# An encoder block on eight cores: each expert dot in two 1024-column pieces, and the last two tiles gather u rows first, then v rows

### What is the reference?

```python
e = (i1[ci // 16] * 128 + i2[ci % 16])          # 16 experts for each of 8 heads and each token
g = jax.nn.softmax(sc, axis=-1)
u = expert_u[e]                                  # rows of 2048 floats
v = expert_v[e]
a = jax.nn.gelu(jnp.einsum('cd,chkd->chk', xc, u))
return jnp.einsum('chk,chkd->cd', g * a, v)
```

### Which lines change?

There are two edits.

**The dot in two pieces.** VectorE computes each dot as two instructions of 1024 columns, b = 0 and b = 1, into two columns of `dot`. `bx_ready` and `dot_done` now count pieces, two to a tile. TensorE may write the first two banks of `kv` for tile i as soon as the first piece of dot(i - 1) is done, and the last two banks after the second piece. ScalarE adds the two partial dots by giving the second one as the bias of the gelu. Each piece writes its own half of the scratch tile `junk`.

**The order of the last gathers.** Tiles 30 and 31 (SPLIT = 2) are both gathered in two pieces, in the order u of 30, u of 31, v of 30, v of 31. The v pieces have the semaphores `v_landed[0]` and `v_landed[1]`, and expert_sum(30) and expert_sum(31) each wait for theirs.

```diff
+TILES = WAVES * PAIRS
+SPLIT = 2
+WHOLE = TILES - SPLIT
...
-                if i < WAVES * PAIRS - 1:
+                if i < WHOLE:
                     pool.indirect_dma_start(uv_of(i)[:], None, a["experts"],
...
                 else:
-
-                    pool.wait_ge(ev["last_rows_ready"], 2)
-                    half_rows = a["experts"].rearrange("n (b d) -> (n b) d", b=2)
+                    if i == WHOLE:
+                        pool.wait_ge(ev["last_rows_ready"], 2)
                     pool.indirect_dma_start(uv_of(i)[:, 0:D], None, half_rows,
-                                            bass.IndirectOffsetOnAxis(ap=last_rows[:, 0:1], axis=0)) \
+                                            bass.IndirectOffsetOnAxis(ap=last_rows[:, 0, i - WHOLE:i - WHOLE + 1], axis=0)) \
                         .then_inc(uv_landed[i % UV_RING], 16)
-                    pool.indirect_dma_start(uv_of(i)[:, D:2 * D], None, half_rows,
-                                            bass.IndirectOffsetOnAxis(ap=last_rows[:, 1:2], axis=0)) \
-                        .then_inc(last_v_landed, 16)
+            for s in range(SPLIT):
+                pool.indirect_dma_start(uv_of(WHOLE + s)[:, D:2 * D], None, half_rows,
+                                        bass.IndirectOffsetOnAxis(ap=last_rows[:, 1, s:s + 1], axis=0)) \
+                    .then_inc(v_landed[s], 16)
...
-                act.wait_ge(ev["dot_done"], i + 1)
-                act.activation(act_t[:, i:i + 1], dot[:, i:i + 1], ACT.Gelu_apprx_tanh).then_inc(ev["gelu_ready"], 1)
+                act.wait_ge(ev["dot_done"], 2 * i + 2)
+                act.activation(act_t[:, i:i + 1], dot[:, i, 0:1], ACT.Gelu_apprx_tanh, bias=dot[:, i, 1:2]).then_inc(ev["gelu_ready"], 1)
...
-                if i:
-                    dve.wait_ge(ev["dot_done"], i)
-                wait_alone(dve, ev["bx_ready"], i + 1)
-                dve.tensor_tensor_reduce(junk[:], uv_of(i)[:, 0:D], kv[:], 1.0, 0.0,
-                                         ALU.mult, ALU.add, dot[:, i:i + 1]).then_inc(ev["dot_done"], 1)
+                for b in range(2):
+                    half = slice(b * D // 2, (b + 1) * D // 2)
+                    if i:
+                        dve.wait_ge(ev["dot_done"], 2 * i - 1 + b)
+                    wait_alone(dve, ev["bx_ready"], 2 * i + b + 1)
+                    dve.tensor_tensor_reduce(junk[:, half], uv_of(i)[:, half], kv[:, half], 1.0, 0.0,
+                                             ALU.mult, ALU.add, dot[:, i, b:b + 1]).then_inc(ev["dot_done"], 1)
...
-                if i:
-                    pe.wait_ge(ev["dot_done"], i)
...
                 for g in range(GROUPS):
+                    if i and g % 2 == 0:
+                        pe.wait_ge(ev["dot_done"], 2 * i - 1 + g // 2)
                     ins = pe.matmul(kv[:, g * GC:(g + 1) * GC], pair, xp[:, g * GC:(g + 1) * GC], start=True, stop=True)
-                ins.then_inc(ev["bx_ready"], 1)
+                    if g % 2:
+                        ins.then_inc(ev["bx_ready"], 1)
...
                 pe.wait_ge(ev["z_ready"], i + 1)
-                if i == WAVES * PAIRS - 1:
-                    pe.wait_ge(last_v_landed, 16)
+                if i >= WHOLE:
+                    pe.wait_ge(v_landed[i - WHOLE], 16)
```

More of the change, by code:

```diff
@@ L186, in block_kernel @@
         gate_t = place("gate_t", [P, WAVES, PAIRS, 2])
-        last_rows = place("last_rows", [P, 2], U32)
-        dot, act_t = place("dot", [P, WAVES * PAIRS]), place("act_t", [P, WAVES * PAIRS])
+        last_rows = place("last_rows", [P, 2, SPLIT], U32)
+        dot, act_t = place("dot", [P, TILES, 2]), place("act_t", [P, TILES])
         z = place("z", [P, Z_RING, 2 * OWN])
@@ L255, in block_kernel @@
         uv_landed = [sem(f"uv_landed{s}") for s in range(UV_RING)]
-        last_v_landed = sem("last_v_landed")
+        v_landed = [sem(f"v_landed{s}") for s in range(SPLIT)]
         hid_in = [sem(f"hid_in{n}") for n in range(4)]
@@ L368, in _ @@
             pool.wait_ge(ev["xp_pool"], 2 * GROUPS)
-            for i in range(WAVES * PAIRS):
+            half_rows = a["experts"].rearrange("n (b d) -> (n b) d", b=2)
+            for i in range(TILES):
                 wave, u = i // PAIRS, i % PAIRS
@@ L895, in take_experts @@
                     for half in range(2):
-                        dve.tensor_scalar(last_rows[:, half:half + 1], bank[:, PAIRS - 1:PAIRS], 2.0, float(half),
+                        dve.tensor_scalar(last_rows[:, half, :], bank[:, PAIRS - SPLIT:PAIRS], 2.0, float(half),
                                           ALU.mult, ALU.add).then_inc(ev["last_rows_ready"], 1)
```

### What does the profiler show before the change?

How to read it: one execution, slowest core, us unless ns; L and a number is a source line. 1 busy time by engine, 2 the same in 40 slices (tenths; PEclk the granted TensorE clock), 3 DMA queues, 4 the chain that set the end, 5 groups by cost and what they waited for, 6 DMA issues and landing times.

```text
span 634.8 us, 5905 instructions; the slowest of 8 cores (629.2 to 634.8 us)
## 1 busy us (share of the span) xinstructions
PE 437.2 (69%) x2418; PEld 195.9 (31%) x2418; DVE 216.7 (34%) x307; ACT 127.1 (20%) x222; POOL 55.7 (9%) x69
## 2 busy tenths in 40 slices
PE   1779984999998889666556565643756566565646
PEld 1445651656655555210000002222221212121211
DVE  3512321632348555420000002131843333434343
ACT  4312122332365455310000003001210000000000
POOL 1330000000000400000000003020121111111110
PEclk9989998899999989865656656575596556556565
DMA  8999999999999999999999999989999999999994
GB/s 223 308 313 334 327 331 332 336 333 331 333 338 342 337 331 336 338 342 336 332 333 343 336 332 338 336 275 310 341 332 336 335 328 332 330 338 335 336 336 150
DMA packets 26667, 205.71 MB, mean 324 GB/s; under 512 B 4240, under 2 KB 5136, under 8 KB 6032
## 3 DMA queue, kind: packets, MB, share of 16 engines
q1 hardware_dynamic: 21888, 138.23, 65.5%
q0 software_dynamic: 4752, 67.11, 31.7%
HBM read 205.06 MB, written 0.26 MB: 323 GB/s over the span
## 4 chain that ended last, share of the span: by engine, by line
DMA 60%; PE 25%; DVE 7%; SPq 4%; issue 2%; ACT 1%; POOL 0%; DVEq 0%; POOLq 0%
DMA w_slot<-in_weights 40%; DMA uv_slot<-in_experts,expert 19%; PE kv L981 9%; PE kv L986 4%; DVE junk L934 4%; PE kv L1261 2%; PE side L965 2%; PE mid L1271 2%; SPq L308 2%; PE mid L1001 2%; SPq L311 1%; PE kv L965 1%; ACT w_hi L426 1%; DVE w_lo L639 1%; PE kv L1214 1%
## 5 line engine op out<-in xcount | busy, mean ns | idle before, releaser
L639 DVE TENSOR_TENSOR w_lo<-w_slot,w_hi 128x1024 fp32r<-128x1024 f32 x64 | 77.1, 1235 | 121.6 <-ACT w_hi L426 121.6
L934 DVE CUSTOM_DVE_ANT_0 junk<-uv_slot,kv 128x2048 f32<-128x2048 f32 x32 | 73.2, 2286 | 125.1 <-DMA uv_slot<-in_experts,expert 98.6
L426 ACT ACTIVATE w_hi<-w_slot 128x1024 fp32r<-128x1024 f32 x64 | 65.4, 1052 | 129.5 <-DMA w_slot<-in_weights 128.0
L981 PE MATMUL kv<-w_hi,tok_hi 128*128 128x512 f32 (+1 forms) x192 | 66.0, 426 | 36.3 <-ACT w_hi L426 15.5
L981 PE MATMUL kv<-w_hi,tok_lo 128*128 128x512 f32 (+1 forms) x192 | 63.5, 414 | 0.0
L1271 PE MATMUL mid<-uv_slot,z 128*32 128x512 f32 x256 | 58.7, 1009 | 1.3 <-ACT z L617 1.3
L1261 PE MATMUL kv<-xp,sel_high 96*128 96x512 f32 x64 | 31.5, 639 | 40.4 <-DVE dot L934 40.4
L986 PE MATMUL kv<-w_lo,tok_hi 128*128 128x512 f32 (+1 forms) x192 | 56.7, 404 | 3.5 <-DVE w_lo L639 3.3
L981 PEld LDWEIGHTS kv<-w_hi,tok_hi 128*128 128x128 f32 (+1 forms) x192 | 34.2, 190 | 64.6 <-issue 46.9
L1261 PE MATMUL kv<-xp,sel_low 96*128 96x512 f32 x64 | 28.8, 593 | 33.1 <-DVE dot L934 33.1
L384 POOL DMA_INDIRECT uv_slot<-in_experts,expert x31 | 29.3, 946 | 175.8 <-PE mid L1271 136.6
(11 more groups left out here) (206 smaller groups left out, 264.0 us busy)
## 6 DMA issues: line engine op xcount, KB each, us to landing
w_slot<-in_weights SPq DMA_DIRECT2D x128, 1024.0 KB, 20.7
hid<-in_hid SPq DMA_DIRECT2D x4, 544.0 KB, 11.5
uv_slot<-in_experts,expert POOLq DMA_INDIRECT x31, 24.5
gain<-in_gain SPq DMA_DIRECT2D x1, 256.0 KB, 14.9
h_own<-in_h_own SPq DMA_DIRECT2D x1, 256.0 KB, 15.1
out_h<-out_sb SPq DMA_DIRECT2D x1, 256.0 KB, 2.1
rpb<-in_rpb SPq DMA_DIRECT2D x1, 224.0 KB, 15.0
alibi<-in_distance SPq DMA_DIRECT2D x1, 136.0 KB, 9.5
```

What stands on the lines that cost most here:

```text
L426: act.activation(w_hi[i % SPLITS][:], w_slot[n % RING][:, first:first + 1024], ACT.Copy).then_inc(ev["hi_ready"], 1)
L639: dve.tensor_tensor(w_lo[i % SPLITS][:], w_slot[n % RING][:, first:first + 1024], w_hi[i % SPLITS][:].bitcast(F32), ALU.subtract).then_inc ...
L934: dve.tensor_tensor_reduce(junk[:], uv_of(i)[:, 0:D], kv[:], 1.0, 0.0, ALU.mult, ALU.add, dot[:, i:i + 1]).then_inc(ev["dot_done"], 1)
L981: pe.matmul(kv[0:size, base + 512 * h:base + 512 * (h + 1)], tok[:, k, first:first + size], hi[:, 512 * h:512 * (h + 1)], start=k == 0 and ...
```

### How long did it take before?

| | us |
|---|---|
| median of 3 runs | 634.67 (634.6 to 637.95) |
| the profiled execution, its own time | 636.61 |
| its span, slowest core (core 5) | 634.8 |
| spans of the 8 cores | 629.2 to 634.8 |
| TensorE busy | 437.2 (69%) |
| VectorE busy | 216.7 (34%) |
| ScalarE busy | 127.1 (20%) |
| GpSimd busy | 55.7 (9%) |
| moved by DMA | 205.71 MB, mean 324 GB/s |

### What was predicted before the run?

DMA bytes bound the steady part, compute the end. Edit 1 counted 0 and the last gathers' order 1.8 us: 634.67 became 632.9 us on the median's scale, own range 632.0 to 633.4, wide range 630.8 to 635.6.

### Did it help?

The kernel needs nearly the same time, 0.42% less.

The changed kernel takes 633.75 us (median of 21 runs, 631.02 to 644.15), the kernel before 636.23 us (21 runs beside them). The ratio is 0.9958, 95% interval 0.9941 to 0.9974: 0.42% or 2.7 us faster, between 1.7 and 3.8 us. The forecast was 632.9 us, 1.8 us and 0.3% faster. The 1.8 us lie inside the measured interval of the gain. The median lies 0.85 us above the forecast: inside the wide range of 630.8 to 635.6 us, and above the forecast's own range of 632.0 to 633.4 us.

A forecast was written before the change was run, and what follows sets the result against it.

The forecast's parts named there:

- Bytes set the pace of the steady part: Expert stage: full DMA engines set the pace, 6.28 us for a tile of 2.097 MB at 334 GB/s.
- the rivals: Expert stage: slot round bounds (faster, 0.07), added VectorE instruction on the path (slower, 0.05), fixed cost per gather (0.05).
- The end is on the path: Last tiles: compute holds expert_sum(31) until 629.61 us on core 5, though its v rows landed at 627.75.
- Size: End of the kernel: expert_sum(31) starts 1.8 us earlier on core 5; 1.35 to 2.6 us across the cores considered.
- Edit 1, the dot in two pieces: nothing, and hidden: VectorE dots: added time is covered by 4.0 us waits for gathers, and earlier slots gain 0.
- Cost of the cut: VectorE: two dot pieces take 2.44 us against 2.287 for a whole dot, 0.15 us more per tile.
- The bias of the gelu: ScalarE gelu: adding the second partial dot as bias is taken as free, 0 to 0.05 us.
- the margin of z(31): Last tile: z(31) is ready 1.7 us before expert_sum(31) can start on its v rows.
- Slots free 0.9 us earlier: Expert stage: spread(i) ends about 0.9 us earlier, so expert_sum(i - 1) frees its slot that much earlier; gain counted as 0.
- A fixed cost for each gather: Rival, last tiles: one more gather costs 0.25 us by the rows or 2.0 by the page; no change, chance 0.05.
- The end shifts: Rival, last tiles: v of 30 and 31 land together, sums run one after the other, 1.98 us more; chance 0.15.

The follow-up runs named there:

- e8: Both edits plus three spare TensorE matmuls after each expert_sum from tile 23 on, three ahead of expert_sum(30), one ahead of expert_sum(31); ratio to the kernel before 0.9982.
- e10: Against e8, two spare matmuls instead of three ahead of expert_sum(30) and none ahead of expert_sum(31); ratio to the kernel before the change 0.9950.

### Why was the prediction right, and where it was not?

- **Bytes set the pace of the steady part**: shown. Each against the nearest kernel of its own chip, four slots (to both edits), twice the dots (to both edits) and 30 more gathers (to the last v rows in two gathers) moved the time by 0.2, 2.1 and 2.5 us, where the rivals had 38, 56 and 60 us.
- **The end is on the path, and the last sum would start with the last landing**: shown. The forecast had 0.05 us behind it, the profile has 0.14 in its chain.
- **Size.** 1.8 us from core 5's rows; the gap fell by 1.98 us on the mean. The whole time fell by 2.7 us, 1.7 to 3.8. Whether the 0.7 us between are anything is open; the three ratios of the changed kernel, 0.9958, 0.9960 and 0.9978, differ by more. That the forecast of 632.9 us came as near as 0.85 us is in part luck: the kernel before measured 636.23 us beside the changed one, 1.56 more than the 634.67 that the forecast started from, and the gain was 0.7 us larger by these medians (2.48 us). The two errors go against each other.
- **"Edit 1, the dot in two pieces: nothing, and hidden": this step failed.** In the steady part it holds as far as the runs can tell. At the end it does not: alone it took 1.28 us of the gap, since spread(31) and dot(31) there stand behind dot(30) with nothing to hide them, and beside edit 2 it still gives 0.44 us (0.56 to 0.12). The timeline of the prediction had the pieces in it, so the sum was right while its two terms were not: 1.8 us was booked on edit 2, whose own share is 1.54.
- **Cost of the cut**: two pieces 2.436 us, forecast 2.44. The fixed cost of an instruction in the Trainium skill (VectorE: DVE Perf Modes, "The TRN2 errata") agrees: 0.16 us by the page, 0.149 in the rows. A gap between the pieces didn't appear; they overlap instead. The second starts 1.15 us behind the first (622.06 and 623.21 on core 1), so a pair lasts 2.37 us, only 0.08 more than the whole dot.
- **The bias of the gelu**: forecast 0 to 0.05 us, measured 0.09. It fell within the margin of z(31), which was 0.7 to 1.9 us on the eight cores.
- **Slots free 0.9 us earlier**: 0.8. From the dot's start to the sum's was 4.35 us on core 5 (597.66 to 602.01) and is 3.58 on core 1 (612.80 - 609.22); spread(i) now takes 2.36 us, as its second half waits 0.3 us for the second piece of the dot.
- **A fixed cost for each gather**: some 0.08 us, taken as 0; one more is nothing that can be seen.
- **The end shifts**: it didn't. v of 30 and v of 31 landed 2.5 us apart, and the sum of tile 30 was done in between. But it was near: on cores 0, 4 and 7, where that sum took 1.94 us, it ended 0.4 us ahead of the last landing.

### What carries over to other kernels?

Where transfers set the pace, cut what is left to compute after the last byte, and send last the bytes that need the least work: here v rows, which need one sum, behind u rows, which need a dot, an activation and the sum. A change that is hidden everywhere in a loop can still be worth its full size in the last pass, where nothing hides it; cost the last pass by itself. And stop once the last step starts with the last landing: a third reordered tile put a new wait in front of it.

### What was not expected of the hardware?

- The last sum runs at either level of TensorE's clock, 1.94 us at a granted 0.50 (1.2 GHz) and 1.07 us at 1.00 (2.4 GHz). In the changed kernel one core of eight had 1.07 at the end. With part of TensorE's idle time filled by spare matmuls in the last eight tiles, six cores (e8) had 1.07 and seven (e10) 1.06 to 1.26. It isn't the spare matmuls alone that bring it about: with the last three tiles reordered and no spare ones, five cores had 1.07.
- Four matmuls of 32 output columns each, into four groups of partitions, take hardly longer than two of them (1.97 against 1.93 us with the first weight load), so such a sum can't be shortened by starting half of it early.
- A bias column makes the one-column gelu 0.09 us longer (0.203 to 0.297 us).
- A tile fetched in two gathers of half rows instead of one cost some 0.08 us more in a full queue.
